# Hybrid decoder trunk: SSD by pairs of heads with the first quarter of the output projection between them, score fills in halves, five modulation tiles among the projection tiles

## The chip, the cores and the metric

One core of one Trainium2 chip runs the whole program. The metric is the time of one execution on the device, in microseconds, as the median of several runs. The core's engines work side by side and wait for each other by semaphores: TensorE (PE in the profile; its weight loads are PEld), VectorE (DVE), ScalarE (ACT), GpSimd (POOL), and SyncE (SP), whose queue issues most transfers. Sixteen DMA engines carry the transfers.

## The reference, cut to what matters

Two decoder layers on 256 tokens of width 1024. Layer 0 mixes tokens with two head groups side by side (HGRN2, 8 heads of 128, and Mamba-2 SSD, 16 heads of 64), which share one input and one output projection; layer 1 with RWKV-7. Each mixer is followed by a mixture of 16 experts (top 2), and every sub-layer is scaled, shifted and gated by six vectors per layer that are computed from the condition `c`.

```python
mod = jnp.einsum('bd,lde->lbe', jax.nn.silu(c), mod_w) + mod_b[:, None, :]
for l in range(DEPTH):
    sh_m, sc_m, gt_m, sh_f, sc_f, gt_f = jnp.split(mod[l], 6, axis=-1)
    h = modulate(rms_norm(x, norm_w[l, 0]), sh_m, sc_m)
    ...
    x = x + gt_m[:, None, :] * y
    h = modulate(rms_norm(x, norm_w[l, 1]), sh_f, sc_f)
    x = x + gt_f[:, None, :] * grouped_moe(h, router_w, router_b, moe_w1[l], moe_w3[l], moe_w2[l])
```

The mixer of layer 0, where the change lies:

```python
proj = jnp.einsum('bsd,de->bse', h, w_in)
q, f_raw, i_val, g_out, z, xbc, dt_raw = jnp.split(proj, bounds, axis=-1)
...
o_a = group_rms_norm(o_a.reshape(bsz, s_len, HG_WIDTH), hg_norm, HG_HEADS) * jax.nn.silu(g_out.astype(f32))
...
dt = jax.nn.softplus(dt_raw.astype(f32) + dt_bias.astype(f32))
a = -jnp.exp(a_log.astype(f32))
y = ssd_chunk_scan(xs_h, dt, a, bm, cm)
y = y + d_skip.astype(f32)[:, None] * xs_h
o_b = group_rms_norm(y.reshape(bsz, s_len, SSM_WIDTH) * jax.nn.silu(z.astype(f32)), ssm_norm, SSM_GROUPS)
o = jnp.concatenate([o_a, o_b], axis=-1).astype(h.dtype)
return jnp.einsum('bse,ed->bsd', o, w_out).astype(h.dtype)
```

For one SSD head the kernel forms y[t] as the sum over s <= t of (C_t . B_s) exp(cum_t - cum_s) dt_s x_s over all 256 tokens, with cum the running sum of dt * a.

## The kernel before

All data is float32. Weights come in tiles of 2 MB (1024 x 512, or 512 x 1024 for output weights) through a ring of six slots in SBUF. The tiles of layer 0's mixer stand in one list (`weight_tiles`, L92): 4 modulation tiles, then the 13 input projection tiles with 8 more modulation tiles among them, the 12 of layer 1's modulation, the 4 of the output projection. Tile n goes to slot n mod 6, and SP, in that order and strictly one after another, waits until tile n - 6 has been used (`wait_used`) and issues the load. Behind the list SP issues the first expert weights: for the slots whose last tile comes ahead of the output tiles at once, then, after `ob_ready` (the SSD's part of the mixer output is normed, and buffers are free), a zero write of the expert rows and the other slots. The experts use eleven slots (six of the ring, five in the arena).

The 24 modulation tiles hold c's product with 512 columns each. Four ways are used: tiles 0 to 3 by PE at the start; 4 to 11 summed by DVE (`mod_sum`, L2161: one TENSOR_SCALAR at L2168 and seven SCALAR_TENSOR_TENSOR at L2170 over 128 x 512) and turned into columns by 16 small PE products (`mod_direct`, L923); 12 to 14 summed by DVE and reduced to a row by one PE product each (L1106); 15 to 23 by eight 32-column PE products each in four column strips (`modulation`, L914), in the SSD stage.

**Projection stage** (L1046). Each of 13 tiles makes two halves of 128 x 512 in banks 0 to 3 (L878 transposed, L891 by token), which ACT evacuates. Behind the tiles PE makes the HGRN2 scores: four fills of diagonal blocks (`diagonal`, L1010) behind tile 4, and for each of seven levels of a hierarchical split two fills of 64 to 16 small products (`level_scores`, L1032, L1026, L1039), all in banks 4 and 5; DVE takes each fill by a mask (L2298, L2275). A level needs differences (POOL L741, DVE L2264 or L2256), an exponential on ACT (L1833) and products on POOL and DVE ahead of it. The small product for dt (L1058) stands behind tile 8. DVE also has the convolution (L2284 to L2287).

**SSD stage.** After HGRN2's outputs (L1077 to L1079), transposes, and the sums for HGRN2's norm (L1125), PE goes through the 16 heads (L1151): `decay_row(h)` (L1136) spreads cum of head h over 128 partitions by a product with a column of the identity, into bank 4 or 5; DVE subtracts cum by column (L2380, L2381), ACT takes the exponential (L1888), DVE multiplies by C.B (L2387), and three heads later PE makes `head_out` (L1147, L1148), two heads in the two 64-column halves of bank 6 or 7. DVE then adds the skip and multiplies by silu(z) (`ssd_out`, L2392, L2394). Nine modulation tiles stand among the heads. The gates of HGRN2's output are eight products and one of 2048 columns (`gate_scan`, L2367, L2369) after head 3.

**Output projection** (`out_projection`, L944): four tiles of 32 products of 256 columns (L955) into banks 0 to 3, the first two from HGRN2's output, the last two from the SSD's. Between the first and the second PE makes the sums for the SSD's norm (L1171). Routing and the experts (L1293, L1331) follow. A float32 product is two MATMUL instructions in the trace, so its counts are twice those of the listings.

Of the kernel before, what the change touches and what calls it, by code (L numbers as in the profile page):

```python
# [65 lines left out]
MOD_LATE = 15  # L66
NSUB = 4
# [24 lines left out]
def weight_tiles():  # L92
# [15 lines left out]
def trunk(nc, t, out):  # L108
# [30 lines left out]
    with ExitStack() as ctx:  # L139
# [177 lines left out]
        xs_full = sem("xs_full")  # L317
        xdt_ready = sem("xdt_ready")
# [46 lines left out]
        perm_kept = sem("perm_kept")  # L365
        perm_landed = sem("perm_landed")
# [7 lines left out]
        slide = [buf(i)[:, 2 * W:2 * W + KB * 63].rearrange("p (k n) -> p k n", k=KB) for i in (10, 1)]  # L374
        MOD_GROUPS = ((0, MOD_FIRST), (MOD_DVE, 24))
        def mod_group(m):
            return [g for g, (a, b) in enumerate(MOD_GROUPS) if a <= m < b][0]

# [4 lines left out]
        def mod_acc(m):  # L383
            return mod_acc_early[m % 4] if m < MOD_DVE else mod_acc_late[m - MOD_DVE]

        def mod_slot(m):
            return plan[0][places[0, "mod"][m]][1:]
# [21 lines left out]
        dtN = sb("dtN", [P, 2, NT, NH])  # L409

# [108 lines left out]
        def _(sp):  # L519
# [37 lines left out]
            def wait_used(l, n):  # L557
# [3 lines left out]
                if kind == "mod" and MOD_FIRST <= 12 * l_mod + j < MOD_LATE:  # L561
                    sp.wait_ge(mod_summed, 12 * l_mod + j + 1 - MOD_FIRST)
                elif kind == "mod":
                    sp.wait_ge(mod_full, 12 * l_mod + j + 1)
# [26 lines left out]
            for l in range((NSUB + 1) // 2):  # L591
# [36 lines left out]
                first_out = places[l, "wo" if l else "out"][0]  # L628
                order = sorted(range(SLOTS), key=lambda slot: last[slot])
                for i, slot in enumerate([x for x in order if last[x] < first_out]):  # L630
# [12 lines left out]
                else:  # L643
                    sp.wait_ge(ob_ready, 1)
# [8 lines left out]
                for slot in [x for x in order if last[x] >= first_out]:  # L653
# [23 lines left out]
        def _(pool):  # L677
# [24 lines left out]
            pool.memset(slide[0], 0.0)  # L702
# [29 lines left out]
            for i, h in enumerate(HALVES + [P]):  # L732
# [11 lines left out]
                pool.tensor_tensor(e[:, :, 0, :], e[:, :, 0, :], kv[:, :, 0, :], ALU.mult).then_inc(ek_ready, 1)  # L744
            pool.wait_ge(proj_full, FULL_IN)
# [53 lines left out]
            pool.dma_start(perm_dram, affine_rows).then_inc(perm_kept, 16)  # L799
            pool.wait_ge(perm_kept, 16)  # L800
# [33 lines left out]
        def _(pe):  # L834
# [316 lines left out]
            for h in range(NH + 3):  # L1151
# [4 lines left out]
                if h >= 3:  # L1156
                    head_out(h - 3)
# [1689 lines left out]
```

## Time and profile before

| what | us |
|---|---|
| median of three runs (lowest, highest) | 1059.48 (1058.33, 1061.12) |
| profiled execution, its own time | 1057.75 |
| its span from first to last instruction | 1056.0 |
| PE busy in the span | 1001.7 (95%) |
| DVE, ACT, POOL busy | 429.9, 266.7, 127.5 |
| moved by DMA | 323.04 MB, mean 306 GB/s |

Clock times below are microseconds from the span's start. A busy time is the sum over an engine's instructions; ends of matmuls are modelled, so what PE costs is read from the starts along the chain. The chain that ended last is followed back from the last instruction: each piece is what the next one waited for, or the work before it on its engine; "issue" is time in which an engine waited for nothing that the profile shows.

### The profile page before, as it was taken

What the parts mean: (1) busy time and instruction counts of PE and PEld (TensorE: products, weight loads), DVE (VectorE), ACT (ScalarE), POOL (GpSimd) and SP (SyncE); (2) the same over time, 40 slices, a digit from 0 to 9 for tenths busy, and PEclk for the clock granted to TensorE, in tenths of its full rate; (3) what the DMA queues carried; (4) which work ended last, traced back from release to release, by engine and by line L of the source; (5) the groups of instructions that cost most, each with busy time, mean ns of one, the idle gap of its engine ahead of it and who ended that gap; (6) DMA issues with size and microseconds to landing.
All of it is one profiled execution on the core that took longest, in us unless ns stands there. A gap on an engine that the chain in (4) does not pass through costs nothing.

```text
span 1056.0 us, 17222 instructions
## 1 busy us (share of the span) xinstructions
PE 1001.7 (95%) x7148; PEld 599.5 (57%) x7148; DVE 429.9 (41%) x944; ACT 266.7 (25%) x485; POOL 127.5 (12%) x156
## 2 busy tenths in 40 slices
PE   5899999999999989999999899999989899999997
PEld 3686587886378643333333588748868533333332
DVE  0444986775731321111111686965451411111113
ACT  2222121435221222111221455234330211111112
POOL 6011333110000021100010202301000200000000
PEclk9999999999999999999999999999999999999999
DMA  9994987248987999999999942000189999999992
GB/s 346 387 350 161 350 321 291 80 160 297 394 344 297 421 360 419 420 421 420 420 420 406 329 156 80 1 1 4 42 316 422 366 421 420 420 421 420 420 420 93
DMA packets 91075, 323.04 MB, mean 306 GB/s; under 512 B 12190, under 2 KB 15704, under 8 KB 66428
## 3 DMA queue, kind: packets, MB, share of 16 engines
q1 hardware_dynamic: 84656, 309.49, 74.4%
q0 software_dynamic: 4576, 8.13, 2.2%
q10 hardware_dynamic: 1772, 4.37, 1.1%
q8 instruction: 56, 0.92, 0.4%
q14 instruction: 15, 0.12, 0.0%
HBM read 319.66 MB, written 9.50 MB: 312 GB/s over the span
## 4 chain that ended last, share of the span: by engine, by line
PE 84%; DMA 5%; DVE 4%; SPq 3%; issue 2%; ACT 1%; ACTq 1%; DVEq 0%
PE bank L878 20%; PE bank L1293 20%; PE bank L1331 10%; PE bank L955 8%; PE bank L891 5%; PE bank L1269 3%; DMA ring<-in_moe_w 3%; SPq L620 2%; PE bank L914 2%; DMA ring<-in_mod_w 1%; PE bank L1612 1%; PE bank L1136 1%; PE bank L1311 1%; DVE arena L2562 1%; PE bank L1513 1%
## 5 line engine op out<-in xcount | busy, mean ns | idle before, releaser
L878 PE MATMUL bank<-arena,ring 128*128 128x256 f32 x960 | 211.9, 382 | 1.2 <-ACT arena L1778 0.8
L878 PEld LDWEIGHTS bank<-arena,ring 128*128 128x128 f32 x960 | 182.6, 191 | 27.9 <-issue 2.8
L1293 PE MATMUL bank<-ring,arena 128*64 128x512 f32 x640 | 141.0, 592 | 1.3 <-issue 1.3
L2562 DVE TENSOR_TENSOR arena<-scratch,bank 128x256 f32<-128x256 f32 x34 | 18.2, 610 | 223.7 <-PE bank L1293 223.7
L1293 PE MATMUL bank<-arena 128*64 128x512 f32 x448 | 99.5, 593 | 2.9 <-issue 1.5
L1293 PEld LDWEIGHTS bank<-ring,arena 128*64 128x64 f32 x640 | 47.0, 137 | 91.1 <-issue 91.1
L955 PE MATMUL bank<-arena,ring 128*128 128x256 f32 x384 | 84.1, 380 | 0.0
L955 PEld LDWEIGHTS bank<-arena,ring 128*128 128x128 f32 x384 | 72.8, 190 | 11.0 <-issue 1.2
L1293 PEld LDWEIGHTS bank<-arena 128*64 128x64 f32 x448 | 32.5, 137 | 66.1 <-issue 63.2
L1331 PE MATMUL bank<-arena 128*64 128x512 f32 x288 | 64.2, 596 | 0.2 <-issue 0.2
L2170 DVE SCALAR_TENSOR_TENSOR arena<-ring,csilu,arena 128x512 f32<-128x512 f32 x77 | 57.9, 752 | 2.7
L1331 PE MATMUL bank<-ring,arena 128*64 128x512 f32 x256 | 57.0, 595 | 1.4 <-DMA ring<-in_moe_w 1.4
L891 PE MATMUL bank<-ring,arena 128*128 128x512 f32 x128 | 55.8, 594 | 0.0
L754 POOL DMA_INDIRECT arena<-token_rows,moved x17 | 17.3, 1020 | 287.6 <-DVE moved L2574 261.7
L1945 ACT ACTIVATE scratch<-bank 128x512 f32<-128x512 f32 x17 | 10.1, 597 | 165.5 <-PE bank L1293 165.5
L1949 ACT ACTIVATE arena<-bank 128x256 f32<-128x256 f32 x34 | 13.4, 394 | 127.8 <-PE bank L1311 127.8
L1331 PEld LDWEIGHTS bank<-arena 128*64 128x64 f32 x288 | 19.9, 137 | 39.7 <-issue 38.5
L891 PEld LDWEIGHTS bank<-ring,arena 128*128 128x128 f32 x128 | 24.2, 190 | 28.9 <-issue 28.7
L1811 ACT ACTIVATE arena<-bank 128x512 f32<-128x512 f32 x28 | 16.2, 598 | 90.8 <-PE bank L878 46.3
L1331 PEld LDWEIGHTS bank<-ring,arena 128*64 128x64 f32 x256 | 17.8, 137 | 37.5 <-issue 34.8
L744 POOL TENSOR_TENSOR arena<-arena 128x1024 f32<-128x1024 f32 x8 | 24.1, 3014 | 88.1 <-ACT arena L1833 88.1
L1927 ACT ACTIVATE arena<-bank,lb_all 128x128 f32<-128x128 f32 x76 | 28.5, 462 | 16.8 <-PE bank L1215 16.8
(415 smaller groups left out, 1243.1 us busy)
## 6 DMA issues: line engine op xcount, KB each, us to landing
ring<-in_moe_w SPq DMA_DIRECT2D x106, 1024.0 KB, 21.5
arena<-in_moe_w SPq DMA_DIRECT2D x86, 1024.0 KB, 20.7
ring<-in_mod_w SPq DMA_DIRECT2D x24, 2048.0 KB, 13.0
ring<-in_ev_w_in SPq DMA_DIRECT2D x13, 2048.0 KB, 14.9
ring<-in_od_w_rkv SPq DMA_DIRECT2D x6, 2048.0 KB, 13.4
ring<-in_ev_w_out SPq DMA_DIRECT2D x4, 2048.0 KB, 20.8
ring<-in_od_w_o SPq DMA_DIRECT2D x2, 2048.0 KB, 11.1
expert_rows<-arena SPq DMA_DIRECT2D x1, 2048.0 KB, 8.8
```

The costliest lines, as they stand in the source:

```text
L620: sp.dma_start(dst, src).then_inc(tile_landed[slot], 16)
L744: pool.tensor_tensor(e[:, :, 0, :], e[:, :, 0, :], kv[:, :, 0, :], ALU.mult).then_inc(ek_ready, 1)
L878: mm = pe.matmul(ps[:, c * S:(c + 1) * S], w_cols(slot)[:, k, (2 * half + c) * P:(2 * half + c + 1) * P], src[:, k, :], start=(k == 0), st ...
L891: mm = pe.matmul(ps[:, :], src[:, k, tt * P:(tt + 1) * P], w_cols(slot)[:, k, :], start=(k == 0), stop=(k == KB - 1))
L914: mm = pe.matmul(row_bank[32 * c:32 * (c + 1), :], slide[g][:, k, 31 - i:63 - i], w_cols(slot)[:, k, :], start=(r == 0 and (m == 0 or m == ...
L955: mm = pe.matmul(bank[d // 2][:, (d % 2) * S:(d % 2 + 1) * S], w_rows(slot)[:, kk, d * P:(d + 1) * P], srcs(4 * j + kk), start=(j == 0 and ...
L1269: mm = pe.matmul(bank[2 * half + tt][:], spread[:, tt * P:(tt + 1) * P], ymoe[:, half * W:(half + 1) * W], start=False, stop=last, skip_gr ...
L1293: mm = pe.matmul(bank[4 + half][e * C:(e + 1) * C, :], hgT[:, kb, e * C:(e + 1) * C], piece(slot, e, kb), start=(kb == 0), stop=(kb == KB ...
L1331: mm = pe.matmul(bank[Y_BANK[l] + half][e * C:(e + 1) * C, :], hidT[:, f, e * C:(e + 1) * C], weight_half(slot, e)[:, v:v + W], start=(f = ...
L1927: ins = act.activation(hgT[:, b, :], bank[FETCH_BANK[l]][:, b * P:(b + 1) * P], ACT.Identity, scale=moe_gain[:, l, b:b + 1], bias=moe_shif ...
L2170: ins = stt(acc, w_cols(slot)[:, k, :], csilu[:, k:k + 1], acc, ALU.mult, ALU.add)
L2562: tt_(hid.rearrange("s (f p) -> s p f", f=FB)[:, :, fs], hsil.rearrange("s (p f) -> s p f", f=FB)[:, :, fs], bank[5][:].rearrange("s (p f) ...
```

## The change

It does five things, all in layer 0's mixer.

1. Score fills are spread. Three diagonal fills stand behind tile 4 and one, with level 0, in the middle of tile 5; levels 1 to 4 are made in two parts, one behind a tile and one in the middle of the next; levels 5 to 7 come one tile earlier. Two of the first fills use bank 7, so fewer wait for DVE. The product for dt moves into the middle of tile 7. DVE's takes, level products and sums are put in a new order by hand.
2. Modulation tiles 15 to 19 move up among the projection tiles in the list (`MOD_ORDER`, `weight_tiles`). DVE sums 15 and 16 (`MOD_SUMMED`), and PE makes a row of each (`mod_summed_row`); 17, 18 and 19 are made by PE's eight products behind tiles 10, 11 and 12. 20 to 23 stay in the SSD stage. The row moves from bank 0 to bank 7.
3. The SSD goes by pairs of heads. POOL copies cum to partitions 32 to 47 by a DMA (`cum_spread`), so that the two heads' decay rows are products in different rows of PE's array (`decay_rows`); the two heads' outputs are issued by turns in the two column halves (`pair_out`), always in bank 6. The subtraction goes from DVE to ACT, as a Relu with a column bias.
4. The first quarter of the output projection is cut in eight parts, one behind each pair (`out_part`); the second quarter holds the norm's sums and the column products of the modulation. HGRN2's gates are made in four parts, two of them ahead of the loop, and the norm's result is released in halves.
5. The output tiles stand among the last modulation tiles in the load list, the fourth behind the third and last.

Core of the diff:

```diff
+MOD_SUMMED = [4, 5, 6, 7, 8, 9, 10, 11, 15, 16, 12, 13, 14]
+MOD_ORDER = [0, 1, 2, 3, 4, 5, 6, 7, 8, 9, 10, 15, 11, 17, 16, 18, 19, 12, 13, 14, 20, 21, 22, 23]
+SCORE_BANK = {2: 7, 3: 4, 4: 5, 5: 7}
...
-        if MOD_FIRST + n < 12:
-            first.append(("mod", 0, MOD_FIRST + n))
-    first += [("mod", 1, j) for j in range(12)]
-    first += [("out", 0, j) for j in range(4)]
+        first += [("mod", 0, MOD_FIRST + n)] if MOD_FIRST + n < 12 else [("mod", 1, (3, 4, 5, 6, 7)[n - 8])]
+    first += [("mod", 1, j) for j in (0, 1, 2, 8)] + [("out", 0, 0)] + [("mod", 1, j) for j in (9, 10)]
+    first += [("out", 0, 1), ("mod", 1, 11), ("out", 0, 2), ("out", 0, 3)]
...
+            pool.wait_ge(dtz, 2)
+            pool.dma_start(cum_rows[32:32 + NH, :], cum_rows[0:NH, :]).then_inc(cum_spread, 16)
...
+            def mod_summed_row(m, window, strip):
+
+                pe.wait_ge(mod_summed, summed_at[m])
+                i = m - MOD_DVE
+                return pe.matmul(bank[7][32 * strip:32 * (strip + 1), :], window[:, 31 - i:63 - i], mod_acc(m),
+                                 start=begins(1, strip), stop=False, skip_group_check=True)
...
+            def out_part(stage, where, j, d, n, srcs):
+
+                _, slot = take(stage, where[j])
+                for kk in range(4):
+                    mm = pe.matmul(bank[d // 2][:, (d % 2) * S:(d % 2 + 1) * S],
+                                   w_rows(slot)[:, kk, d * P:(d + 1) * P], srcs(4 * j + kk),
...
+            def in_the_middle(n):
+
+                if n == 5:
+                    diagonal(3)
+                    level_scores(0)
+                elif 6 <= n <= 9:
+                    level_scores(n - 5, (1,))
+                    if n == 7:
+                        time_steps()
+
+            def at_the_end(n):
+
+                if n == 4:
+                    for m in range(3):
+                        diagonal(m)
+                elif 5 <= n <= 8:
+                    level_scores(n - 4, (0,))
+                elif 9 <= n <= 11:
+                    level_scores(n - 4)
+                if n == 9:
+                    pe.wait_ge(dtz, 1)
+                    mod_summed_row(15, early_ones, 0).then_inc(mod_full, 1)
+                elif n == 10:
+                    modulation(17, bank[7])
...
+            def decay_rows(pr):
+
+                if pr:
+                    pe.wait_ge(dec_diff, 2 * pr)
+                for c in range(2):
+                    h = 2 * pr + c
+                    fs = slice(32 * c, 32 * c + NH)
+                    mm = pe.matmul(decay_bank(h)[:, 0:S], ident[fs, 32 * c + h:32 * c + h + 1].to_broadcast([NH, P]),
+                                   cum_rows[fs, :], start=True, stop=True)
+                mm.then_inc(row_full, 1)
+
+            def pair_out(pr):
+                pe.wait_ge(dec_mat, 2 * pr + 2)
+                if pr:
+                    pe.wait_ge(y_ready, pr)
+                for tt, cols_of, taken in ((0, slice(0, S), slice(0, S)), (1, slice(P, S), slice(S, S + P))):
+                    for c in range(2):
+                        h = 2 * pr + c
+                        mm = pe.matmul(bank[6][c * HEAD:(c + 1) * HEAD, cols_of],
+                                       xdt[:, tt, h * HEAD:(h + 1) * HEAD], dec[:, h % NDEC, taken],
...
+            for pr in range(NH // 2):
+                pair_out(pr)
+                if pr + 2 < NH // 2:
+                    decay_rows(pr + 2)
+                if pr == 0:
+                    pe.wait_ge(oa_ready, 2)
+                out_part(0, outs, 0, pr, 4, mixer_out)
+                if pr in (1, 3, 5):
+                    modulation_step()
...
+            def decay_diff(h):
+                act.wait_ge(row_full, h // 2 + 1)
...
+                    ins = act.activation(dec[:, h % NDEC, dst], row[:, cols_of], ACT.Relu, scale=-1.0,
+                                         bias=dtN[:, 1, tt, h:h + 1])
...
+            for pr in range(NH // 2 + 1):
+                if pr < NH // 2:
+                    decay_mult(2 * pr)
+                    decay_mult(2 * pr + 1)
+                    if pr in (3, 5):
+                        gate_scan(2 if pr == 3 else 3)
+                if pr:
+                    ssd_out(pr - 1)
```

How this moves instructions, at the three places that the prediction rests on. First, PE behind projection tile 7 of the kernel before: dt's eight products and both fills of a level (banks 4 and 5) in one run.

```order
L923 MATMUL bank6<-ones,arena 32x1 x15
L1058 MATMUL bank7<-arena 16x256 [waits small_landed]
L1058 MATMUL bank7<-arena 16x256 x7
L1026 MATMUL bank4<-arena 16x16 [waits score_evac,eq_ready,ek_ready]
L1026 MATMUL bank4<-arena 16x16 x31
L1026 MATMUL bank5<-arena 16x16 [waits score_evac]
L1026 MATMUL bank5<-arena 16x16 x31
```

PE in and behind tile 7 of the change: dt in the middle of the tile, with a fill of level 2, and one fill of level 3 at its end.

```order
L898 MATMUL bank2<-arena,ring 128x256 x15
L1072 MATMUL bank5<-arena 32x16 [waits score_evac,eq_ready,ek_ready]
L1072 MATMUL bank5<-arena 32x16 x31
L1088 MATMUL bank7<-arena 16x256 [waits score_evac,small_landed]
L1088 MATMUL bank7<-arena 16x256 x7
L898 MATMUL bank3<-arena,ring 128x256 [waits proj_evac]
L898 MATMUL bank3<-arena,ring 128x256 x15
L960 MATMUL bank6<-ones,arena 32x1 [waits mod_summed]
L960 MATMUL bank6<-ones,arena 32x1 x15
L1072 MATMUL bank4<-arena 32x16 [waits score_evac,eq_ready,ek_ready]
L1072 MATMUL bank4<-arena 32x16 x31
```

So a run that held dt and two fills is now two runs of one fill each, half a tile apart. Second, PE in the SSD stage of the kernel before, one head with a modulation tile, and the next head's row.

```order
L1136 MATMUL bank4<-scratch,ident 128x256 [waits dec_diff]
L914 MATMUL bank0<-ring,arena 32x512 [waits tile_landed3]
L914 MATMUL bank0<-ring,arena 32x512 x7
L1147 MATMUL bank7<-arena 64x256 [waits dec_mat]
L1148 MATMUL bank7<-arena 64x128
L1136 MATMUL bank5<-scratch,ident 128x256 [waits dec_diff]
```

PE in the loop of the change, the second pair, which has a modulation tile.

```order
L1216 MATMUL bank6<-arena 64x256 [waits y_ready,dec_mat]
L1216 MATMUL bank6<-arena 64x256
L1216 MATMUL bank6<-arena 64x128 x2
L1205 MATMUL bank4<-scratch,ident 128x256 [waits dec_diff]
L1205 MATMUL bank5<-scratch,ident 128x256
L985 MATMUL bank0<-arena,ring 128x256 [waits tile_landed4]
L985 MATMUL bank0<-arena,ring 128x256 x3
L943 MATMUL bank7<-ring,arena 32x512 [waits tile_landed5]
L943 MATMUL bank7<-ring,arena 32x512 x7
```

Every pair's output now waits for `y_ready` of the pair before, and four products of the output projection stand between two pairs. Third, SP's queue at the end of the load list of the kernel before.

```order
L542 DMA ring<-in_mod_w 128x8x512 [waits mod_full] x3
L542 DMA ring<-in_ev_w_out 128x4x1024 [waits mod_full] x4
L620 DMA ring<-in_moe_w 128x2048 [waits mod_full]
L646 DMA expert_rows<-arena 2048x1x256 [waits basics,ob_ready]
```

The same stretch of the change.

```order
L559 DMA ring<-in_mod_w 128x8x512 [waits mod_summed]
L559 DMA ring<-in_ev_w_out 128x4x1024 [waits mod_full]
L559 DMA ring<-in_ev_w_out 128x4x1024 [waits tile_used]
L637 DMA ring<-in_moe_w 128x2048 [waits mod_full]
L663 DMA expert_rows<-arena 2048x1x256 [waits basics,ob_ready]
```

The last output tile now waits for `tile_used`, the end of the first output quarter, and the first expert loads (three slots instead of two) stand behind it.

## Rows read from the trace of the kernel before

**Rows 1.** The page's chain that ended last, share of the span by engine.
```profile
PE 84%; DMA 5%; DVE 4%; SPq 3%; issue 2%; ACT 1%; ACTq 1%; DVEq 0%
```

**Rows 2.** The chain in order of time: start us, us, what; from the output projection on.
```profile
298.05 14.01 PE bank L955 x64
312.06 3.45 PE bank L1171 x16
...
329.44 13.82 PE bank L955 x64
...
376.79 13.97 PE bank L1293 x64
...
552.93 29.70 DMA ring<-in_moe_w
```

**Rows 3.** Windows: busy us (instructions) by engine, granted clock, DMA share, GB/s.
```profile
290.00:298.00 8.00, 6.81 (x67) 4.08 (x65) 7.86 (x22) 2.09 (x4) 0.00 (x0) 1.00 1.03 407
...
312.00:322.00 10.00, 10.00 (x48) 8.81 (x47) 3.46 (x9) 3.88 (x4) 0.00 (x0) 1.00 0.04 17
...
385.00:582.00 197.00, 193.55 (x926) 70.00 (x922) 30.17 (x86) 39.01 (x78) 17.06 (x17) 1.00 1.01 417
```

**Rows 4.** The chain in order of time, SSD stage.
```profile
257.20 1.85 PE bank L914 x16
...
280.43 0.58 PE bank L1147 x2
281.01 0.22 PE bank L1148 x2
281.23 0.62 PE bank L1136 x2
```

**Rows 5.** The chain in order of time, projection stage.
```profile
107.64 1.39 issue
...
176.44 2.38 issue
179.04 15.70 PE bank L878 x64
...
242.13 0.73 issue
```

**Rows 6.** The window behind the second stop, columns as in rows 3.
```profile
180.00:185.00 5.00, 5.00 (x19) 4.18 (x18) 4.89 (x6) 0.00 (x0) 1.03 (x1) 0.74 0.62 224
```

**Rows 7.** Timeline of DVE, projection stage: start us, us, instruction, idle before and releaser.
```profile
111.29 0.48 DVE L2168 TENSOR_SCALAR arena<-ring,csilu 128x512 f32<-128x512 f32 x1
111.80 5.47 DVE L2170 SCALAR_TENSOR_TENSOR arena<-ring,csilu,arena 128x512 f32<-128x512 f32 x7
...
147.18 2.11 DVE L2168 TENSOR_SCALAR arena<-ring,csilu 128x512 f32<-128x512 f32 x1
...
212.55 0.73 DVE L2275 COPY_PREDICATED arena<-level,bank 128x512 f32<-128x512 int32 x1 [0.20 <-PE bank L1026]
```

**Rows 8.** Instructions on the tensor of the modulation weights: time from issue to landing.
```profile
DMA to landing us min/median/max: 7.8/13.0/21.7
```

**Rows 9.** Timeline of PE, layer 1's mixer.
```profile
715.22 1.14 PE L1513 MATMUL bank<-arena 64*128 64x256 f32 x8
```

**Rows 10.** Groups by line and shape, 242 to 330 us: busy us, mean ns, idle before.
```profile
L2387 DVE TENSOR_TENSOR arena<-arena 128x384 f32<-128x384 f32 x16 | 8.8, 548 | 0.0
L1888 ACT ACTIVATE arena<-arena 128x384 f32<-128x384 f32 x16 | 8.4, 522 | 25.0 <-DVE arena L2381 25.0
...
L2392 DVE SCALAR_TENSOR_TENSOR arena<-arena,dskip,bank 128x256 f32<-128x256 f32 x8 | 3.8, 474 | 0.0
...
L2369 DVE TENSOR_TENSOR arena<-arena 128x2048 f32<-128x2048 f32 x1 | 2.3, 2291 | 0.0
```

**Rows 11.** Groups by line and shape on ACT, whole span.
```profile
L1974 ACT ACTIVATE arena<-bank,vcols 128x256 f32<-128x256 f32 x16 | 6.0, 488 | 2.5 <-PE bank L1395 2.5
```

**Rows 12.** Timeline of PE, SSD stage: the column products of the modulation.
```profile
293.37 0.45 PE L901 MATMUL bank<-strip_sum,arena 128*32 128x16 f32 x32
```

More of the change, by code:

```diff
@@ L627, in _ @@
                 last = [max(n for n in range(n_stage) if n % SLOTS == slot) for slot in range(SLOTS)]
-                first_out = places[l, "wo" if l else "out"][0]
+                early = [slot for slot in range(SLOTS) if plan[l][last[slot]][0][0] not in ("wo", "out")]
                 order = sorted(range(SLOTS), key=lambda slot: last[slot])
-                for i, slot in enumerate([x for x in order if last[x] < first_out]):
+                for i, slot in enumerate([x for x in order if x in early]):
                     wait_used(l, last[slot])
@@ L652, in _ @@
                     first_load(9, (1,))
-                for slot in [x for x in order if last[x] >= first_out]:
+                for slot in [x for x in order if x not in early]:
                     wait_used(l, last[slot])
@@ L903, in mod_columns, with begins @@
                 mm.then_inc(mod_cols, 1)
+            begun = set()
+            def begins(group, strip):
+                fresh = (group, strip) not in begun
+                begun.add((group, strip))
+                return fresh
             def modulation(m, row_bank):
-                _, slot = take(0, places[0, "mod"][m])
+                _, slot = take(0, mod_place[m])
                 g = mod_group(m)
@@ L942, in router_const, with out_projection @@
                 mm.then_inc(M[l]["const_full"], 1)
[L944 to L946 removed]
+            def out_part(stage, where, j, d, n, srcs):
[3 more added lines that the diff above has]
+                                   w_rows(slot)[:, kk, d * P:(d + 1) * P], srcs(4 * j + kk),
+                                   start=(j == 0 and kk == 0 and d % 2 == 0),
+                                   stop=(j == n - 1 and kk == 3), skip_group_check=True)
+                if d % 2 if j == n - 1 else d == KB - 1:
+                    mm.then_inc(tile_used, 1)
+            def out_projection(stage, where, n, srcs, ready, parts):
+                for j in parts:
                     ready(j)
@@ L1019, in level_scores @@
                 if h < P:
-                    for tt in range(NT):
+                    for tt in parts:
                         ps = score_bank()
@@ L1119, in _ @@
+            outs = places[0, "out"]
+            mixer_out = lambda i: oa[:, i, :] if i < KB else yT[:, i - KB, :]
             pe.wait_ge(dtz, 3)
+            pe.wait_ge(cum_spread, 16)
             pe.wait_ge(xdt_ready, 4)
-            for u in range(4):
-                if u >= 2:
-                    pe.wait_ge(stat_ln, u - 1)
-                for c in range(2):
-                    mm = pe.matmul(bank[4 + u % 2][:, c * S:(c + 1) * S], ones[:, 0:P], fT[:, 2 * u + c, :],
-                                   start=True, stop=True)
-                mm.then_inc(stat_full, 1)
+            decay_rows(0)
```

381 lines of the change are left out of this document (190 added, 191 removed).

## The prediction

> **What bounds the kernel now.** I read four views, from coarse to fine. The page's chain that ended last says that 84% of the span is work of PE and 5% a wait for a DMA [rows 1], so time comes off only where PE's own sequence gets shorter, or where PE stands. The same chain in order of time shows two kinds of stretch [rows 2]. Up to 526 us PE goes almost without a break from the output projection (its first quarter at 298.05, its third at 329.44) through routing to the experts of layer 0 (376.79); at their end a weight transfer ends last (552.93, for 29.70 us). The windows show why [rows 3]: from 385 to 582 PE is busy 193.55 of 197 us and the DMA engines 1.01 of the time at 417 GB/s. PE and transfers are level there, so a gain ahead of the experts survives only if the transfers come forward as far as PE does. Between 312 and 322 the DMA engines are idle (0.04). That is the room.
>
> In the stretch that the change rewrites, one SSD head costs PE 0.62 for its decay row and 0.58 + 0.22 for its output, with 1.85 for each modulation tile among them [rows 4]; 16 x 1.42 + 9 x 1.85 is 39.4 of the 40.85 us from 257.20 to 298.05. So PE bounds it, not DVE or ACT. In the projection stage the chain shows PE standing 1.39 and 2.38 us with nothing that the profile names, and 0.73 at its end [rows 5]. After the 2.38 the granted clock is 0.74 in one window of 5 us, that is partly 1.2 instead of 2.4 GHz [rows 6]; the tile under it takes 15.70 instead of 14.01.
>
> **The change, part by part** (minus is earlier; clock times are those of the trace of before).
>
> *Projection stage.* Each of the two stops stands behind 86 to 88 small products in one run, counted in the listing. Fills now come in halves between half tiles, and the longest run is 80; runs of 80 that the stage has already show no stop. So I take away 1.39 + 2.38, the 1.69 of the slow clock, and the 0.73, which the last modulation tile put there now covers. Bounds: none of it or all 6.19. Added to PE: tiles 17, 18, 19 at 1.85, and one summed row each for 15 and 16. Such a row is 512 columns with no neighbour strip beside it, twice the 14.01/32 = 0.44 of a product of 256: 0.88. Together 7.31. DVE gets two more sums of 0.48 + 5.47 [rows 7], which its idle time takes up. But SP has the eighth projection tile's load behind that of a modulation tile, which waits for DVE's seventh sum. That sum follows a fill that moves by half a tile less the stops before it (4.6), and takes and products of the next level that are put ahead of it (some 4), so it ends near 126 instead of 117. A transfer lands at best 7.8 us after issue [rows 8] and the tile behind it 5.4 later, at 139.2; PE wants it at 138.8: 0.4. Stage: -6.19 + 7.31 + 0.4 = **+1.5**.
>
> *Prologue of the SSD.* The old products in another order, then two pairs of decay rows with a tile between: 0.58 + 1.85 + 0.58 = 3.0. A pair is two heads' rows in separate rows of the array; four such products of 256 columns, two halves by turns, take 1.14 in layer 1 [rows 9], so 0.58 a pair. Bounds 0.44 (perfect overlap) and 1.24 (none). Before the first output PE waits for the second head: a handover of 0.2 from PE [rows 7], two Relu on ACT, one exponential 0.52, one product on DVE 0.55 [rows 10], and 0.1 for other handovers. The Relu take the place of DVE's subtractions, and no row shows them. The nearest is a 256-column evacuation with a column bias, 0.49 [rows 11]; two of them, one narrower, lie between 0.49 and 0.98. I take 0.7, as back-to-back ones overlap. Wait: 2.05. Both: **+5.1**.
>
> *The loop of eight pairs*, each with an eighth of the first output quarter. On PE: output 0.80 (two heads side by side in 64 columns each, as the experts' products, of which 64 of 512 columns take 13.97, as many as of 256 at full width [rows 2]), rows 0.58, output part 14.01/8 = 1.75 plus 0.18 for a change of the array's shape (a decay row takes 0.62 now, in a long run it would be 0.44). That is 3.31, or 5.16 with a tile, which three pairs have. But the outputs now share one bank, so the next pair's wait until DVE has taken this one's: 0.80 + 0.58 + 0.2 + 0.7 + 0.52 + 0.55 + 2 x 0.47 + 0.1 = 4.39. In two pairs without a tile DVE also gates two heads of the other mixer ahead of that, 2 x 0.47 + 2.29/4 = 1.51: 5.90. The last two pairs have no rows to make, 2.73 each. Loop: 4.39 + 3 x 5.16 + 2 x 5.90 + 2 x 2.73 = **37.1**. ACT's share of a pair, 2 x (0.7 + 0.52), and DVE's, 2 x 0.55 + 2 x 0.47, stay under that.
>
> The Trainium skill (TensorEngine Tiling (Array Packing), Tiling Modes) says that a change of the tiling mode drains the array; this loop changes it three or four times a pair, so the rule speaks against interleaving. The trace agrees in kind, 0.62 against 0.44. Without the drain the five pairs that PE itself bounds would be 0.9 shorter together.
>
> *Sum.* The loop ends at 257.20 + 1.5 + 5.1 + 37.1 = 300.9. The second output quarter follows: 13.82, the statistics 3.45 [rows 2] and 32 column products 0.45 [rows 12]; the norm behind the statistics has five of the quarter's eight parts (8.8) to hide under. The third quarter starts at 318.6 instead of 329.44: **-10.8**.
>
> *Transfers.* The fourth output tile's load now waits for the slot of the first, which is free only at the loop's end, and SP holds the first expert loads behind it. So the DMA engines run dry in the loop, and 13 tiles of 2 MB (that one, the eleven expert tiles that fit, the zero write) have to pass from 300.9 on: 13 x 2.097 MB at 417 GB/s = 65.4, and 2.4 to start: 368.7. The experts start at 376.79 - 10.8 = 366.0 and free a first tile a quarter of 13.97 later, so the slots are full just when refilling can begin. The gain is kept with no reserve: from here on a us of the loop is a us of the end.
>
> The profiled execution took 1057.75, 1.73 under the median of the runs. 1057.75 - 10.8 = 1046.9; against the median **1048.7**. About 0.3% (3.2 us) is what a measurement can tell from no change.
>
> **Rivals.**
> 1. *PE's pace* (0.10). If handovers and Relu are short enough, a pair costs 3.31: 8 x 3.31 - 2 x 0.58 + 3 x 1.85 = 30.9, 6.2 less: 1042. For it: PE bounded this stretch. Against: one bank, and ACT between two steps of DVE.
> 2. *DVE late in the projection stage* (0.15). A sum starts with 0.48 where DVE is alone and with 2.11 elsewhere [rows 7]. If the four sums 7, 8, 15 and 16 all meet that, loads and score takes slip by up to 4 x 1.63 = 6.5: 1055. For it: the eighth tile's cover is already gone. Against: DVE has idle time in the stage.
> 3. *The rows don't overlap* (0.08), so a part of the change does not do what it says: 1.24 instead of 0.58 in eight pairs, 5.3: 1054. Against: layer 1's 64-row products do.
> 4. *Slower: the clock in the loop* (0.08). PE would stand 1 to 2.6 us in each pair without a tile. After 2.38 of standing the lower level came; from 290 to 298, with PE busy 6.81 of 8 us, it stayed 1.00 [rows 3]. At 1.2 GHz PE's parts double: 6.62 + 3 x 10.32 + 2 x 7.28 + 2 x 5.46 = 63.1, 26 more: 1075. It decides from 14.0 of these on, when over half of the loop runs at the lower level. The Trainium skill (TensorE: Matmul & The Clock Gate, "A second HAM failure mode") describes just that, a clock that falls again and again when PE idles briefly as banks are cycled. One fall in the stage is all that this trace bears out.
>
> **How the numbers follow.** The forecast has 0.55, the rivals 0.10, 0.15, 0.08 and 0.08; 0.04 is left for a gain used up in several places. The forecast's own bounds (Relu 0.2 a head either way, rows from 0.44, the stops kept) make it 1044 to 1055. Rivals 1 to 3 lie from 1042 to 1055, so the range is 1041 to 1056; it leaves out rival 4 and the tails. Faster takes the forecast and rivals 1 to 3 but for a late end of the second: 0.84. Within 0.3%: 0.08. Slower: 0.08.
>
> **What would show it.** Right: no stop of over 1 us in PE's chain from 105 to 240; pairs of some 4.4, 5.2 and 5.9 us by their place; the loop ending near 301; the third output quarter near 318.6; DMA engines idle in the loop, then full until the experts end; the experts' end as far forward as their start. Wrong: a wait for a projection tile, pairs nearer 3.3 or above 6, a granted clock under 1 in the loop, decay rows of 1.2 a pair, or experts that start 11 us earlier and end as late as before.

## The result, and the profile after

The changed kernel takes 1055.78 us (median of 20 runs, 1051.03 to 1059.33) against 1060.24 (20 runs, 1058.15 to 1062.83) of the kernel before: 0.9952, interval 0.9939 to 0.9965. In three later comparisons it came to 0.9937 (0.9915 to 0.9959), 0.9937 (0.9918 to 0.9956) and 0.9957 (0.9936 to 0.9977). So it is faster by 0.4 to 0.6%, some 4.5 to 7 us, where 1.0% or 10.8 us was forecast; the predicted 1048.7 is 7 us too low. The measured 1055.78 lies just inside the range of 1041 to 1056, but that is luck: the range's upper end was worked out from stops that stay, decay rows that do not overlap and a late DVE, and hardly any of the loss came from these. The profiled execution took 1052.45, 3.3 under the median, with a span of 1050.7.

First the page of the changed kernel: the chain that ended last, by engine, to be held against [rows 1].

```profile
PE 80%; DMA 6%; DVE 5%; SPq 4%; ACT 2%; issue 2%; ACTq 1%; DVEq 0%
```

PE has less of the chain; DMA, DVE and SP's queue have more. The chain in order of time (start us, us, what) tells where.

```profile
127.85 13.97 DMA ring<-in_ev_w_in
141.86 7.17 PE bank L898 x32
...
244.88 1.85 PE bank L943 x16
246.74 0.42 PE bank L1144 x2
...
265.69 1.47 PE bank L1216 x8
267.16 1.15 PE bank L1205 x4
268.31 3.71 PE bank L985 x8
272.02 1.12 PE bank L1216 x8
...
277.55 0.80 PE bank L1216 x8
...
283.28 0.87 PE bank L1216 x8
...
288.56 0.80 PE bank L1216 x8
...
299.56 0.80 PE bank L1216 x8
...
302.29 0.80 PE bank L1216 x8
...
322.96 13.82 PE bank L985 x64
...
370.32 13.97 PE bank L1376 x64
...
547.29 30.63 DMA ring<-in_moe_w
```

From one L1216 to the next is one pair: 6.33, 5.53, 5.73 and 5.28 us for the first four, and from 299.56 to 302.29, the seventh, 2.73. The third output quarter starts 6.48 us ahead of [rows 2], not 10.8, and the layer-0 experts (370.32 against 376.79) keep that; but they end at 577.92 instead of 582.63, only 4.71 ahead. Next, windows of the changed kernel (columns as in [rows 3]).

```profile
265.00:270.00 5.00, 4.31 (x16) 2.85 (x17) 1.57 (x3) 2.62 (x8) 0.00 (x0) 0.58 1.03 398
270.00:275.00 5.00, 5.00 (x23) 3.18 (x23) 1.39 (x5) 1.72 (x6) 0.00 (x0) 0.74 1.06 398
...
280.00:306.00 26.00, 21.26 (x135) 13.18 (x134) 12.63 (x27) 11.56 (x27) 0.00 (x0) 1.00 0.00 1
306.00:312.00 6.00, 6.00 (x59) 5.05 (x58) 1.21 (x8) 0.47 (x1) 0.00 (x0) 1.00 0.98 346
...
385.00:582.00 197.00, 191.45 (x914) 69.08 (x915) 32.24 (x88) 40.97 (x80) 17.06 (x17) 1.00 1.00 411
```

Two things are to be seen. The granted clock is 0.58 and 0.74 in the first pair, that is 1.2 GHz for some 6 us: this pair's output part takes 3.71 us, and the same eight products at 2.4 GHz, as in the second pair, 1.92. And the DMA engines, idle from 280 to 306, are full from the loop's end on. Last, PE's waits between 80 and 345 us (us in total, times, longest).

```profile
PE bank L1216 <- DVE arena L2497: 4.7, 2, 2.4
PE bank L1216 <- DVE arena L2490: 1.9, 1, 1.9
PE bank L1072 <- issue: 0.9, 1, 0.9
PE bank L898 <- DMA ring<-in_ev_w_in: 0.7, 1, 0.7
```

The stops of 1.39 and 2.38 us of [rows 5] are gone. Three new ones stand in the loop, 1.9 ahead of the first pair and 2.4 in the third and the fifth. DVE's seventh sum, behind which SP holds the eighth projection tile's load, starts as in [rows 7]:

```profile
121.42 0.47 DVE L2269 TENSOR_SCALAR arena<-ring,csilu 128x512 f32<-128x512 f32 x1
121.93 5.48 DVE L2271 SCALAR_TENSOR_TENSOR arena<-ring,csilu,arena 128x512 f32<-128x512 f32 x7
```

Four traces of the changed kernel (this one and three taken with the experiments) against the profiled execution before, stretch by stretch, in us (the old products are the first that PE makes behind the projection stage, HGRN2's outputs, L1077 before and L1144 after):

| stretch | before | forecast | four traces |
|---|---|---|---|
| first projection tile to the SSD's old products | 207.17 | +1.5 | +2.8, +2.2, +2.1, +2.9 |
| from there to the third output quarter | 86.58 | -12.3 | -10.4, -11.0, -7.3, -7.2 |
| from there to the experts | 47.35 | 0 | 0.0 each |
| layer-0 experts | 205.84 | 0 | +1.8, +1.5, +2.0, +1.9 |
| from their end to the end | 473.37 | 0 | -0.6, -0.4, -0.3, -0.2 |

### The profile page after: what moved, and what is told of

It reads as the page before. It is cut to its first block, busy times and chain, and to the rows that moved or that the text cites. A ratio compares the mean times of both kernels' runs of the same rounds, so it can differ in the third digit from the quotient of the medians.

```text
span 1050.7 us, 17207 instructions
## 1 busy us (share of the span) xinstructions
PE 994.8 (95%) x7120; PEld 594.5 (57%) x7120; DVE 436.8 (42%) x931; ACT 275.7 (26%) x518; POOL 122.6 (12%) x158
## 4 chain that ended last, share of the span: by engine, by line
PE 80%; DMA 6%; DVE 5%; SPq 4%; ACT 2%; issue 2%; ACTq 1%; DVEq 0%
PE bank L898 19%; PE bank L1376 18%; PE bank L1414 10%; PE bank L985 8%; PE bank L911 5%; SPq L637 4%; PE bank L1352 3%; DMA ring<-in_moe_w 3%; PE bank L943 2%; DMA ring<-in_mod_w 1%; DMA ring<-in_ev_w_in 1%; PE bank L1695 1%; PE bank L1394 1%; DVE arena L2666 1%; PE bank L1596 1%
## 5 line engine op out<-in xcount | busy, mean ns | idle before, releaser
L898 PE MATMUL bank<-arena,ring 128*128 128x256 f32 x960 | 211.4, 381 | 2.0 <-ACT arena L1862 0.8
L985 PE MATMUL bank<-arena,ring 128*128 128x256 f32 x384 | 88.0, 387 | 0.0
L2271 DVE SCALAR_TENSOR_TENSOR arena<-ring,csilu,arena 128x512 f32<-128x512 f32 x91 | 75.9, 834 | 3.2
L1352 PE MATMUL bank<-arena,level 128*128 128x512 f32 x72 | 32.5, 594 | 0.0
```

The source lines that it names most:

```text
L898: mm = pe.matmul(ps[:, c * S:(c + 1) * S], w_cols(slot)[:, k, (2 * half + c) * P:(2 * half + c + 1) * P], src[:, k, :], start=(k == 0), st ...
L985: mm = pe.matmul(bank[d // 2][:, (d % 2) * S:(d % 2 + 1) * S], w_rows(slot)[:, kk, d * P:(d + 1) * P], srcs(4 * j + kk), start=(j == 0 and ...
L1352: mm = pe.matmul(bank[2 * half + tt][:], spread[:, tt * P:(tt + 1) * P], ymoe[:, half * W:(half + 1) * W], start=False, stop=last, skip_gr ...
L2271: ins = stt(acc, w_cols(slot)[:, k, :], csilu[:, k:k + 1], acc, ALU.mult, ALU.add)
```

## The experiments

Ratios are to the kernel before on the same chip. Kernels between two empty rows of the table ran on one chip, one after the other.

| kernel | median us | ratio (interval) |
|---|---|---|
| before again | 1059.34 | 0.9998 (0.9984 to 1.0012) |
| changed, again | 1051.24 | 0.9937 (0.9915 to 0.9959) |
| expert loads first | 1051.85 | 0.9933 (0.9911 to 0.9956) |
| first stop filled | 1053.56 | 0.9954 (0.9935 to 0.9973) |
| | | |
| changed, third | 1053.93 | 0.9937 (0.9918 to 0.9956) |
| taking first on DVE | 1047.53 | 0.9887 (0.9865 to 0.9908) |
| three edits | 1043.56 | 0.9842 (0.9828 to 0.9856) |
| fills not spread | 1064.28 | 1.0041 (1.0026 to 1.0057) |
| | | |
| changed, fourth | 1055.73 | 0.9957 (0.9936 to 0.9977) |
| all stops filled | 1052.75 | 0.9928 (0.9906 to 0.9949) |
| gates behind the taking | 1047.79 | 0.9882 (0.9860 to 0.9904) |
| three edits, loads swapped | 1040.85 | 0.9814 (0.9792 to 0.9836) |

**The kernel before, again.** No edit.

> The kernel before, unchanged, to list the granted clock of its runs. Theory A (the time that the change lost in its median is paid in falls of the clock, one more or fewer from run to run): the mean clock of these runs stays within 0.002 of the profiled 0.995, and their times within 5 us of each other. Rival (the clock varies as much with either kernel): means from 0.986 to 0.995, and times that follow them.

The mean clock of its 12 runs goes from 0.991 to 0.997, the times from 1057.07 to 1061.91. So its clock varies too, and the expectation of 0.002 either way fell. But it goes less low: over the 24 runs of the kernel before in this comparison the mean is 0.9936, over the first 20 of the changed kernel 0.9912 (0.986 to 0.995), and there the time follows it, from 1051.0 to 1051.4 at 0.995 to 1058.5 to 1059.3 at 0.986.

The second trace of the kernel before shows a fall in the SSD stage itself, which the first does not. PE stands only 0.8 us there, in both. Of the second trace, PE's wait, the tile behind it in the chain, and the window:

```profile
PE bank L1136 <- DVE arena L2381: 0.8, 1, 0.8
...
274.78 3.13 PE bank L914 x16
...
275.00:280.00 5.00, 5.00 (x26) 1.48 (x22) 2.81 (x8) 1.05 (x2) 0.00 (x0) 0.66 1.05 387
```

The tile takes 3.13 instead of 1.85, and from the old products to the third quarter it is 88.22 us instead of the 86.58 of the table. So a fall can follow a short stop too, and the table's base is a trace without one.

**The changed kernel, three more times.** No edit.

> The changed kernel, unchanged, for a second trace and as the base of the two edits beside it. Theory A: a ratio of 0.993 to 0.997 to the kernel before, times spread over some 8 us that follow the mean clock (about 1051 at 0.995, 1059 at 0.986), and in the trace stops of 2.4 us in the third and the fifth pair, and one or more falls to 1.2 GHz behind a stop of the loop. Rival: the profile shows no fall in the loop, and its time is still some 1052 to 1056.

In this trace the first pair keeps 2.4 GHz and takes 4.28 us. The fourth, behind the stop of 2.4, takes 6.93 instead of 5.28: the fall came there. The third quarter starts at 320.18.

> The changed kernel once more, as the base of the three beside it and for a third trace. Theory A (the timeline is close to the forecast up to the third output quarter, and what is missing is lost to falls of the clock in the loop and to 1.7 us more in the layer-0 experts): the stretch from the SSD's old products to the third output quarter 74 to 77 us (86.6 before), the experts 207.4 to 207.7 us (205.8 before), one fall at one of the loop's three stops of about 2 us, not always the same. Rival (the loss sits behind the experts, in layer 1): over 474 us from the experts' end to the end, which is 473.4 before.

The rival is out, with 473.0 us behind the experts, and the loss lies where theory A put it. But it is larger than theory A allowed: 79.31 us from the old products to the third quarter (74 to 77 expected), 207.84 for the experts, and two falls of the clock instead of one, in the first pair (6.18 us) and in the fourth. Of the changed kernel's third trace, the fourth pair in the chain:

```profile
283.36 1.55 PE bank L1216 x8
284.91 1.15 PE bank L1205 x4
286.06 3.71 PE bank L985 x8
289.77 1.95 PE bank L943 x16
291.72 0.80 PE bank L1216 x8
```

And the window of it:

```profile
283.40:289.70 6.30, 6.30 (x20) 3.81 (x20) 2.13 (x5) 2.18 (x6) 0.00 (x0) 0.50 0.01 1
```

Each product takes up to twice its usual time, and the pair 8.36 us.

> The changed kernel, as the base of the three beside it. Theory: a ratio of 0.993 to 0.997 again, and at least one fall of the clock behind one of the loop's stops, which makes a pair 1.6 to 3.1 us longer than the 5.28 (with a tile) or 4.28 (the first) that it takes at 2.4 GHz.

As in the third: 6.08 us in the first pair, 8.41 in the fourth, 79.36 to the third quarter.

**Expert loads first.** SP issues them ahead of the fourth output tile's load.

```diff
-                        if tile[0] == "wo":
+                        if tile[0] == "wo" or tile == ("out", 0, 3):
                             continue
...
                     first_load(slot)
+                if not l:
+                    n = places[0, "out"][3]
+                    wait_used(0, n - SLOTS)
+                    load(plan[0][n][0], plan[0][n][1])
```

> SP issues the first expert loads of the three slots that modulation tiles leave ahead of the fourth output tile's load. Theory (from the loop's end on the transfers bound the layer-0 experts, and the 28 us without a transfer in the loop are the cause): some 6 MB pass in the loop, 15 us of transfer; the experts start at 370 as they do now and end at about 574 instead of 578, and the kernel is 3 to 4 us faster than the changed one. Rival (PE bounds the experts anyway): within 1 us of the changed kernel, with the transfers idle somewhere else instead.

The time is that of the changed kernel beside it, so the 3 to 4 us did not come. The windows of this kernel say why.

```profile
280.00:306.00 26.00, 21.53 (x128) 13.07 (x129) 11.65 (x25) 9.93 (x24) 0.00 (x0) 0.93 0.54 202
...
310.00:322.00 12.00, 12.00 (x57) 10.58 (x56) 3.46 (x9) 3.88 (x4) 0.00 (x0) 1.00 0.22 89
...
370.00:400.00 30.00, 29.06 (x140) 11.31 (x142) 5.46 (x19) 5.90 (x10) 4.69 (x5) 1.00 0.92 362
```

The loop is filled (0.54 instead of 0.00), and the engines are idle later: from 310 to 322, where SP waits for `ob_ready`, and in part from 370 on, with all slots full. The experts take 206.42 us, against 207.38 in the changed kernel's trace beside it: some 1 us is there, less than these times can tell. Of the theory only that part holds: not the hole in the loop alone, also the number of slots limits how far the transfers run ahead.

**First stop filled.** Two products that nothing reads, behind the second pair of decay rows.

```diff
             decay_rows(1)
+            keep_running(2, bank[6])
```

> Two products of 512 columns that nothing reads stand in the stop of 1.9 us ahead of the first pair. Theory (that stop brings the clock down, and the first pair pays 6.3 us instead of 3.4 to 4.4): the granted clock is 1.00 from 262 to 275, the first pair takes at most 4.4 us, the loop ends 2 to 3 us earlier, and so do the transfers that wait for its end and the layer-0 experts; the time is 2 to 3 us less than that of the changed kernel. Rival (the clock falls at the stops of 2.4 us further on instead): no gain, and a fall between 280 and 295.

The first pair keeps 2.4 GHz (4.28 us), but the fourth takes 6.91: a fall at a later stop, as the rival said. That the time is no better than that of the changed kernel beside it (the intervals overlap widely) decides nothing, as in that one's trace the first pair had no fall either.

**Taking first on DVE.** `ssd_out` of a pair goes ahead of the next pair's `decay_mult` and of `gate_scan`.

```diff
             for pr in range(NH // 2 + 1):
+                if pr:
+                    ssd_out(pr - 1)
                 if pr < NH // 2:
                     decay_mult(2 * pr)
...
-                if pr:
-                    ssd_out(pr - 1)
```

> DVE takes a pair's output ahead of the next pair's decay products and gates. Theory (the stops of the third and the fifth pair come from what stands ahead of the taking on DVE, not from the one output bank as such): the two stops of 2.4 us and the one of 1.1 in the first pair are gone or under 0.3, the pairs without a tile take 3.4 to 3.6 us, the loop ends 5 to 6 us earlier, no fall of the clock behind the first pair; the experts start 5 to 6 us earlier and end as much earlier, as the transfers start at the loop's end; 5 to 7 us faster than the changed kernel. Rival (the bank's own chain, output, taking, next output, sets the pace): stops of over 1 us stay, and at most 2 us are gained.

The theory held. PE's waits from 262 to 306 us in this kernel:

```profile
PE bank L1216 <- DVE arena L2490: 1.9, 1, 1.9
```

And three pairs of its chain:

```profile
269.52 0.80 PE bank L1216 x8
...
274.73 0.80 PE bank L1216 x8
...
278.08 0.80 PE bank L1216 x8
...
283.30 0.80 PE bank L1216 x8
```

With a tile 5.21 us, without 3.35, and one stop is left, behind which the clock did not fall in this trace. So it is the order on DVE that costs, not the one output bank as such. From the old products to the third quarter it is 68.24 us, and the experts start at 362.77 and take 207.46, as they do in the changed kernel. By the medians 6.4 us are gained on the changed kernel beside it, as expected.

**Gates behind the taking.** Only `gate_scan` moves behind `ssd_out`.

```diff
                     decay_mult(2 * pr + 1)
-                    if pr in (3, 5):
-                        gate_scan(2 if pr == 3 else 3)
                 if pr:
                     ssd_out(pr - 1)
+                if pr in (3, 5):
+                    gate_scan(2 if pr == 3 else 3)
```

> Only the two gates of the other mixer go behind the taking of the output on DVE; the decay products stay ahead of it. Theory (the gates are 1.5 us of a pair without a tile, the chain through rows, ACT and DVE the rest): the third and the fifth pair take 4.2 to 4.4 us instead of 5.73, as the first does, the stops there are 0.9 to 1.1 us, and the loop ends 2.8 us earlier; with the taking ahead of the products as well they took 3.35. Rival (the gates are hidden in the chain): 5.7 us still.

The waits of this kernel from 262 to 306 us:

```profile
PE bank L1216 <- DVE arena L2490: 1.9, 1, 1.9
PE bank L1216 <- DVE arena L2497: 1.7, 2, 0.9
```

And its third pair in the chain:

```profile
275.82 0.80 PE bank L1216 x8
...
280.03 0.87 PE bank L1216 x8
```

4.21 us and stops of 0.9, as expected; so the gates were 1.5 of the 5.73. By the medians it gains 7.9 us on the changed kernel beside it, far more than 2.8. In the traces it is 73.02 us from the old products to the third quarter against 79.36: behind the stops of 0.9 the clock did not fall, only in the first pair (6.41 us). The ratios of this kernel and of taking first are alike (0.9882 and 0.9887): that the whole taking ahead is worth more than the gates alone is to be seen in the traces (68.24 against 73.02 us), not in the times.

**All stops filled.** The stops stay, but PE works in them, on products with weights of zero that add nothing to the sums.

```diff
             for pr in range(NH // 2):
+                for _ in range({1: 2, 3: 5, 5: 5}.get(pr, 0)):
+                    pe.matmul(bank[0][:, 0:S], zeros[:, 0:P], ones[:], start=False, stop=False,
+                              skip_group_check=True)
                 pair_out(pr)
```

(and the two products of the first stop.)

> The loop's stops are kept but filled: two idle products ahead of the first pair, and ahead of the second, fourth and sixth pair 2, 5 and 5 products of 256 columns with weights of zero, which add nothing to the output's sums. Theory (the stops cost twice, once as standing and once as a fall of the clock behind them): the pairs keep 4.3, 5.3 and 5.7 us, no fall between 255 and 310 us, 74 to 75 us from the SSD's old products to the third output quarter (75.6 to 79.3 in the changed kernel); 2 to 3 us faster than the changed kernel, and a mean clock higher by some 0.002. Rival (the falls come at these places whatever PE does, or cost nothing at the end): as many falls, or a time within 1 us of the changed kernel.

The window of the loop in this kernel:

```profile
262.00:300.00 38.00, 37.56 (x229) 23.04 (x226) 18.52 (x41) 17.46 (x46) 0.00 (x0) 1.00 0.43 166
```

The pairs take what they took at 2.4 GHz (4.29, 5.27, 5.73), the clock stays at 1.00, and it is 73.93 us from the old products to the third quarter (245.85 to 319.78). The mean clock of the runs is 0.9952 against 0.9903, their spread 4.3 us against 10.9, the median 3.0 less. The intervals of the two ratios overlap, so that size is not sharp, and the mean clock also holds falls outside the loop (near 30 and 780 us in most traces of both kernels). That the loop's falls vanish when PE works in the stops is shown: this trace has none there, and all four of the changed kernel have one or two. The experts take 208.87 us here, so part of the gain is lost in them.

**Fills not spread.** The halves of the score fills go back behind their tiles.

```diff
                 if n == 5:
-                    diagonal(3)
                     level_scores(0)
-                elif 6 <= n <= 9:
-                    level_scores(n - 5, (1,))
-                    if n == 7:
-                        time_steps()
+                elif n == 7:
+                    time_steps()
...
-                    for m in range(3):
+                    for m in range(4):
                         diagonal(m)
                 elif 5 <= n <= 8:
-                    level_scores(n - 4, (0,))
+                    level_scores(n - 4)
```

> Only the spread of the score fills is undone: the products between half tiles go back behind the tile, in runs of up to 100. Theory (the stops stand behind long runs of small products): stops of over 1 us with no cause that the profile shows come back behind tiles 4 to 8, 3 to 6 us of them, with a fall of the clock behind the longest; the time is 3 to 6 us longer than that of the changed kernel. Rival (the stops came from waits on DVE that the new order of loads has moved, and the spread is worth nothing): within 1.5 us of the changed kernel and no stop of over 1 us.

PE's waits from 20 to 345 us in this kernel:

```profile
PE bank L1066 <- issue: 4.8, 1, 4.8
...
PE bank L1050 <- issue: 2.1, 1, 2.1
```

And the tiles behind these stops, in its chain:

```profile
109.46 8.76 PE bank L911 x16
...
184.22 16.17 PE bank L898 x64
```

Two stops, 6.9 us, and behind each a tile at the lower clock (8.76 instead of 7.06, 16.17 instead of 14.01): 10.8 us together, and 10.4 by the medians. So the spread is what removed them. It is more than the 3 to 6 expected, since the stop behind tile 8 is 4.8 us and was 2.38 before, though its run is shorter (80 small products, 88 before, which held dt's). So the length of the run alone does not set the stop.

**Three edits together**, expert loads first, first stop filled, taking first.

> The three edits together: expert loads ahead of the fourth output tile's, two idle products in the first stop, and DVE's taking first. Theory: no stop of over 1 us and no fall of the clock between 240 and 345 us; the third output quarter near 312 to 315 and the experts at 359 to 362, ending at 565 to 568; 1042 to 1046, that is 7 to 10 us under the changed kernel, with a spread of the runs like that of the kernel before or smaller. Rival (transfers take it back): the experts start that early and take 209 us or more.

No stop of over 1 us and no fall between 240 and 345. The third quarter starts at 315.51 and the experts at 363.02, a little later than expected, and they end at 568.89: 205.87 us, what they took before. Against taking first alone (207.46) the freed transfers are worth 1.6 us. The experts take 205.87 to 206.42 us in the three traces with freed loads (this one, expert loads first, and the next) and 207.38 to 208.87 in the nine without.

**And the eighth projection tile's load ahead of the modulation tile's.**

```diff
+                turn = list(range(len(plan[l])))
+                if l == 0:
+                    turn[17:19] = [18, 17]
```

> The three edits that ran together, and SP issues the eighth projection tile's load ahead of the modulation tile that waits for DVE's seventh sum. Theory (PE's wait of 0.7 to 1.3 us for that tile is that order and nothing else): no wait for a projection tile, the SSD's old products start some 209.4 - 1.1 = 208.3 us or less after the first projection tile, and the kernel takes 0.7 to 1.3 us less than the three edits alone (0.984 of the kernel before). Rival (the next modulation tile is late in its place): a wait for a modulation sum or tile of about 1 us, and no gain.

PE's wait for the tile is gone, but the stage takes 209.03 us, not 208.3 or less. Its median is 2.7 lower than that of the three edits, the spans of the two traces are alike (1040.5 and 1040.6), and the intervals of the ratios overlap: a gain of its own is not shown. This version beats both kernels, 0.9814.

A second output bank for the loop was not tried, since bank 7 holds the modulation row there; nor were two halves of bank 6. What either would give stays open.

## Why the prediction was off, step by step

- **The bound, and what bounds the loop: held.** Pairs of 4.28, 5.28, 5.73 and 2.72 us where the clock stayed up (forecast 4.39, 5.16, 5.90, 2.73). With the stops filled, the way from the old products to the third quarter is 73.93 us; the forecast's was 74.3. The terms for decay rows (0.63 to 0.65 a pair, forecast 0.58), summed rows (0.85; 0.88) and the gates (1.5; 1.51) stand. Rivals 1 and 3 are out for the kernel as it is; rival 1's pace of 3.31 a pair is what it reaches (3.35) when DVE takes first.
- **The clock: the step that failed most.** The sum put falls of the clock in the loop at nothing, though it put stops of 1.0 to 2.6 us there and had seen one fall behind 2.38 [rows 5, 6]. Rival 4 was right in place and cause, and wrong as all or nothing: it was asked to hold over half of the loop, and single falls were priced nowhere. Eight traces keep the first stop, and in six of them a fall followed it. Seven traces keep the two stops of 2.4 us, and in six of them a fall came behind one of the two. Four stops of 0.9 to 1.1 us in the changed kernel and its variants had none, but one of 0.8 in the second trace of the kernel before had one. A fall behind the first stop costs 2.1 to 2.3 us, with what it leaves to the second pair; in a pair with a tile it costs 1.6 to 3.1. That makes 1.6 to 5.4 us in the four traces (75.56 to 79.36 against 73.93 with the stops filled), and 3.0 by the medians of the filled and the unfilled kernel. The Trainium skill (TensorE: Matmul & The Clock Gate, "A second HAM failure mode") names PE idling briefly between groups of products as the cause of a clock that swings. The traces agree, with one or two falls in eight pairs and not a lasting swing.
- **Transfers: "kept with no reserve" came out 1.8 us short.** Engines idle in the loop, then full, came as forecast. But the layer-0 experts took 1.5 to 2.0 us more, and it is not the lateness of the loop's end (302 to 309, forecast 300.9) that does it, since the experts start late by as much. From the start of the last pair to the experts' end it is 275.4 to 276.9 us in all nine traces that hold the expert loads back, whether that pair starts at 294.64 (taking first) or at 312.24 (fills not spread); the forecast's own figures give 273.7. With the loads freed it is 274.1 to 274.6, so holding them back is the cause of most of it. Which part of the estimate for 13 tiles was too short stays open.
- **Projection stage: +2.1 to +2.9 instead of +1.5.** The stops went as forecast, though the length of a run was not the whole reason for them. DVE's seventh sum held the eighth tile, as forecast. It ended at 127.41 (forecast near 126, in an execution that began its first projection tile 1.08 later), but the tile landed 14.4 us behind it, at 141.82, and not 13.2. That is 0.7 to 1.2 us of waiting in the four traces instead of 0.4. To this comes 0.2 to 0.9 of a stop with no cause shown. Rival 2 named the right engine, but its condition did not come: in all four traces every sum from the seventh on starts with 0.47 or 0.48, none with 2.11.

The means of these over the four traces (3.7 for the clock, 1.8, 1.0) add up to 6.5, which turns -10.8 into -4.3. The stretches of the table add up to -5.1 on the mean, as the loop without falls is 0.4 shorter than forecast and what is behind the experts 0.4; the four pairs of medians lie 4.4 to 8.3 us apart. When the first projection tile begins (35.3 to 37.6 us, 35.7 and 37.0 in two traces of the kernel before) is not the change's doing.

## What to carry to other kernels

Price a stop of PE twice, once as standing and once by the chance of a fall of the clock behind it, and weigh it in every pass of a loop, not as all or nothing; one trace of a kernel may by chance show no fall. Where two engines hand a buffer back and forth, look at what stands ahead of the handing back in the other engine's order before blaming the buffer; here two lines moved on DVE gave 6.4 us, about as much as the whole change beside it (6.5). Where transfers and PE are level behind a stretch, look for loads that stand in a queue behind one that waits, though their own places are free: freeing them gave the experts back 1 to 1.6 us here.

## What the runs showed of the hardware that was not expected

The stops of PE with no cause in the profile end a while behind an instruction transfer. In the kernel before one packet of the instruction queue, 0.02 MB, passes in the quarter of a us from 106.25 and one in that from 176.25, and the stops end at 109.03 and 178.82. With the fills not spread it is 106.75 and 181.50, and 109.11 and 183.97. This is the row of the quarter from 181.50 in the list of queues of that kernel (packets, MB, share of 16 engines):

```profile
q8 instruction: 1, 0.02, 27.8%
```

Each time PE goes on 2.4 to 2.8 us after the quarter begins. That PE had used up its instructions fits all four, since small products of some 15 ns use them up fast, and so does the stop's dependence on more than the run's length; it was not tested by itself. In both kernels 13 such packets pass between 100 and 245 us, so a packet alone makes no stop. Why the last packet came only 2.3 us after PE had stopped is open. The Trainium skill (Runtime: NRT & Kernel Launch, Instruction fetch mechanics) says that an engine fetches its instructions in blocks of 16 KiB by a DMA queue of its own, and that the cost of crossing a block is mostly hidden. The packet's size agrees; the 1.4 to 4.8 us of these stops were not hidden.
